# Order of loads and start of stores around the mixer's end in a decoder step

### What does this kernel compute?

```python
mod = (jax.nn.silu(c) @ w_ada + b_ada).reshape(B, 6, 1, D_MODEL)
sh1, sc1, g1, sh2, sc2, g2 = [mod[:, i] for i in range(6)]
h = x * (1 + sc1) + sh1
qa, ka, va, qb, kb, vb, ga, gb = jnp.split(h @ w_in, W_IN_SPLITS, axis=-1)
...
oa, ob, new_state = mixer(qa, ka, va, qb, kb, vb, pos)   # two attention branches, cached and new keys
merged = (jax.nn.sigmoid(ga) * (oa.reshape(B, S, DSA_OUT) @ w_pa)
          + jax.nn.sigmoid(gb) * (ob.reshape(B, S, MOBA_WIDTH) @ w_pb))
x = _layer_norm(ALPHA * x + g1 * (merged @ w_o), ln1_g, ln1_b)
# then a SwiGLU mixer with w_up, w_down; the new keys and values are outputs as well
```

### What was edited?

Mixer weight tile 8 is asked for before chunk 17. The first gate weights and the keys of batch 0 are asked for between chunks 17 and 18, the keys of batch 1 and the second gate weights between chunks 18 and 19. GpSimd waits for seven turned pieces of cached keys before it issues its stores of new keys and values.

```diff
         load_mix(7)
+        load_mix(8)
         load_start(17)
+        load_static(GATE0)
+        load_kv(0, 0)
         load_start(18)
-        load_mix(8)
+        load_kv(1, 0)
+        load_static(GATE0 + 1)
         load_start(19)
-        load_kv(0, 0)
-        load_kv(1, 0)
-        load_static(GATE0)
-        load_static(GATE0 + 1)
         sp.wait_ge(ada_used, 19)
         load_kv(2, 0)
...
         for kind, turned_to, done in ((0, k_tok, stored_k), (1, v_tok, stored_v)):
             pool.wait_ge(turned_to, 8)
+            pool.wait_ge(kt_turned, 7)
             for g in range(4):
```

### What did one profiled run look like?

How to read it: one execution, slowest core, us unless ns; L and a number is a source line. 1 busy time by engine, 2 the same in 40 slices (tenths; PEclk the granted TensorE clock), 3 DMA queues, 4 the chain that set the end, 5 groups by cost and what they waited for, 6 DMA issues and landing times.

```text
span 530.8 us, 10077 instructions
## 1 busy us (share of the span) xinstructions
PE 507.1 (96%) x3932; PEld 460.2 (87%) x3932; DVE 294.3 (55%) x564; ACT 223.5 (42%) x370; POOL 94.3 (18%) x137
## 2 busy tenths in 40 slices
PE   5899899999999999999999699999999999999997
PEld 3668789888778998986898499999999999999996
DVE  0555677758435453454976867553654444366344
ACT  1424443325435553447434464463444443333312
POOL 2000121126900000000433508651011100000000
PEclk9999999999998999998999999999999999999999
DMA  8999996496995820837243717599877744364102
GB/s 257 394 393 391 382 388 242 150 375 200 320 319 189 269 81 10 265 129 232 85 159 123 239 37 237 166 333 314 317 255 251 259 166 170 109 225 165 41 0 90
DMA packets 85437, 115.80 MB, mean 218 GB/s; under 512 B 3785, under 2 KB 67465, under 8 KB 84884
## 3 DMA queue, kind: packets, MB, share of 16 engines
q1 hardware_dynamic: 83572, 102.76, 57.1%
q0 software_dynamic: 1824, 12.47, 6.4%
HBM read 111.94 MB, written 13.57 MB: 236 GB/s over the span
## 4 chain that ended last, share of the span: by engine, by line
PE 76%; DMA 8%; SPq 6%; DVE 4%; ACT 3%; issue 2%; POOL 0%; ACTq 0%; DVEq 0%; POOLq 0%
PE psum L743 21%; PE psum L745 19%; PE psum L744 19%; DMA raw<-in_w_up 3%; PE psum L764 2%; SPq L565 2%; PE psum L916 2%; DMA ada_s<-in_w_ada 2%; SPq L583 2%; PE psum L1036 2%; DMA raw<-in_w_in 2%; PE psum L989 1%; ACT w_hi L496 1%; PE psum L1022 1%; PE psum L980 1%
## 5 line engine op out<-in xcount | busy, mean ns | idle before, releaser
L501 DVE TENSOR_TENSOR w_lo<-raw,w_hi 128x1024 fp32r<-128x1024 f32 (+1 forms) x120 | 146.7, 1226 | 151.5 <-ACT w_hi L496 151.3
L743 PE MATMUL psum<-act_hi,w_hi 128*128 128x288 f32 x736 | 223.0, 303 | 6.0 <-DVE act_lo L1841 3.6
L744 PE MATMUL psum<-act_lo,w_hi 128*128 128x288 f32 x736 | 217.8, 296 | 0.0
L745 PE MATMUL psum<-act_hi,w_lo 128*128 128x288 f32 x736 | 217.3, 295 | 0.0
L496 ACT ACTIVATE w_hi<-raw 128x1024 fp32r<-128x1024 f32 (+1 forms) x120 | 124.2, 1040 | 109.8 <-PE psum L745 87.9
L743 PEld LDWEIGHTS psum<-act_hi,w_hi 128*128 128x128 f32 x736 | 138.9, 189 | 20.3 <-issue 16.6
L745 PEld LDWEIGHTS psum<-act_hi,w_lo 128*128 128x128 f32 x736 | 139.2, 189 | 0.0
L744 PEld LDWEIGHTS psum<-act_lo,w_hi 128*128 128x128 f32 x736 | 139.1, 189 | 0.1
L743 PE MATMUL psum<-f_hi,w_hi 128*128 128x288 f32 x176 | 52.4, 298 | 0.6 <-DVE f_t L1878 0.6
L744 PE MATMUL psum<-f_lo,w_hi 128*128 128x288 f32 x176 | 51.9, 295 | 0.0
L745 PE MATMUL psum<-f_hi,w_lo 128*128 128x288 f32 x176 | 51.8, 294 | 0.0
(11 more groups left out here) (213 smaller groups left out, 588.0 us busy)
## 6 DMA issues: line engine op xcount, KB each, us to landing
raw<-in_w_up SPq DMA_DIRECT2D x22, 1024.0 KB, 5.9
ada_s<-in_w_ada SPq DMA_DIRECT2D x20, 1024.0 KB, 10.6
raw<-in_w_in SPq DMA_DIRECT2D x17, 1024.0 KB, 9.4
raw<-in_w_down SPq DMA_DIRECT2D x10, 1024.0 KB, 4.9
out<-in_cache_kv_a POOLq DMA_DIRECT2D x16, 504.0 KB, 7.0
raw<-in_w_ada SPq DMA_DIRECT2D x4, 1024.0 KB, 5.4
raw<-in_w_o SPq DMA_DIRECT2D x4, 1024.0 KB, 4.9
raw<-in_w_in SPq DMA_DIRECT2D x4, 768.0 KB, 11.6
```

The costliest lines, as they stand in the source:

```text
L501: nc.vector.tensor_tensor(part(w_lo, slot4, by_rows), raw_half(rslot, hh, by_rows), part(w_hi, slot4, by_rows).bitcast(F32), ALU.subtract) ...
L743: nc.tensor.matmul(out, hi_l, hi_r, start=start, stop=False, skip_group_check=True)
L744: nc.tensor.matmul(out, hi_l, lo_r, start=False, stop=False, skip_group_check=True)
L745: return nc.tensor.matmul(out, lo_l, hi_r, start=False, stop=stop, skip_group_check=True)
```

### How long did it take before?

| | before |
|---|---|
| median of 3 runs | 531.23 us (530.69 to 532.5) |
| profiled execution: time / span | 532.36 us / 530.8 us |
| TensorE busy | 507.1 us, 96% of the span |
| VectorE / ScalarE / GpSimd busy | 55% / 42% / 18% |
| granted TensorE clock, mean | 0.99 of full |
| HBM traffic | 236 GB/s over the span |

### What did the forecast say?

The prediction took TensorE to bound the kernel wherever the change acts. Its gains, 0.6 + 0.3 = 0.9 us at best, went with a forecast of 530.3 us, range 528.3 to 532.2.

### Did it help?

New time over old: 1.0075, so slower.

| | before | after |
|---|---|---|
| median of 33 runs each | 531.71 us (528.96 to 535.73) | 535.97 us (533.56 to 543.01) |
| ratio, after to before | | 1.0075, 95% interval 1.0056 to 1.0094 |
| profiled execution: time / span | 532.36 / 530.8 us | 536.31 / 534.7 us |
| TensorE busy | 507.1 us | 510.3 us |

The kernel became slower by about 4 us. The ratio compares fast runs; one run of the kernel after (543.01 us) counted as slow. First the windows of the kernel after: start and end, length, busy us of PE, PEld, DVE, ACT, POOL with their instructions, granted clock, DMA share, GB/s.

The account below looks back on a forecast made before the run.

Parts of the forecast that it names:

- Earlier gate weights give back 0.6 us: First gate weights, asked for behind chunk 17, land before ScalarE's split needs them; TensorE's 0.6 us modulation-row wait goes.
- The 0.3 us wait for the keys of batch 7 vanishes: Batch 7 keys, issued at about 142.8 us, meet a shorter queue, so TensorE's 0.3 us wait was expected to vanish.
- The sum of 0.9 us at best: Total predicted gain: 0.6 us from the modulation-row wait plus 0.3 us from the wait for batch 7 keys.
- All that earlier data can return is idle time of TensorE: Asking earlier, from 88 to 102 us, can return only TensorE's idle time, since it does not shorten a matmul.
- The clock dip at the last scores: Scores at 162.62 us, at mean clock 0.91, might lose the dip: 1.2 us or more back, chance one in four.
- The strongest way to end slower: Batch 7 keys share DMA with all stores, land some 2 us later; TensorE waits, ending about 533 us; slower overall 0.13.

### Why was the prediction wrong: an engine freed early started a long instruction ahead of a short one?

The forecast was 530.3 us; the kernel took 535.97, against 531.71 before, a ratio of 1.0075 (1.0056 to 1.0094). The main cause is a collision between GpSimd and VectorE that the new order of loads set up. GpSimd's 6.04 us multiply now starts at 124.63 us, ahead of VectorE's small add of the modulation row at 125.72 us. The add, which took 0.20 us before, takes 4.56 us and ends only when the multiply is all but done (130.28 and 130.67 us). TensorE waits 4.2 us for the copies behind it and then runs at half its clock until about 136.6 us, which costs about 3.0 us more. With the multiply made to wait for that add, and all else of the change kept, the kernel took 529.5 us, 0.9973 (0.9951 to 0.9994) of the kernel before. With the multiply moved up in the old kernel, and no load or store moved, the add took 4.79 us and the time was 1.0155 (1.0091 to 1.0219) of it.

Point by point:

- *Earlier gate weights give back 0.6 us, in which TensorE waited for ScalarE's modulation row.* Right: that wait is gone and TensorE is busy for all of 102 to 126 us, where it was idle for 0.56 us.
- *The 0.3 us wait for the keys of batch 7 vanishes.* It did in the trace of the changed kernel, but behind the new delay. With the collision taken away TensorE waited 1.3 us for keys at the same place, so this term was wrong. The sum of 0.9 us at best is near the 1.0 us between the medians of that kernel and the kernel before (529.5 and 530.51), but as far as the profiles show that is luck: from ScalarE's eviction at 101.07 us before (99.63 in that kernel), ahead of the stretch that the loads change, to TensorE's first scores of the prompt, its profile took 71.13 us and that of the kernel before 71.03.
- *All that earlier data can return is idle time of TensorE.* This is the step that failed. It counted the waits that early data takes away and put those that a freed engine can make at nothing, without a reason; they came to 4.2 us of waiting and about 3.0 us at the low clock. ScalarE no longer stood 4.84 us for the gate weights, so its eviction of the last rotated tile came at 116.99 us and not at 120.55, and GpSimd's chain behind that tile moved up by 4.3 us. VectorE's add hangs on TensorE's last half tile and moved up by 1.3 us only (0.54 us of both was there at 57 us already, ahead of the moved loads). The gap of 1.67 us between the add's end and the multiply's start became an overlap.
- *The clock dip at the last scores might go, if closing gaps upstream avoids it.* It went: 1.00 in the profile from 155 to 173 us, where it was 0.91. That closing gaps did it is not shown: it was 1.00 there too with the stores held alone and with the multiply moved up alone, where TensorE still waited 0.8 and 0.7 us for the modulation row; the 0.3 us wait for keys was absent in both. And a new dip, at 0.50 from 131.5 to 136 us, came ahead of it, after TensorE had stood idle.
- *The strongest way to end slower: the keys of batch 7 meet the stores.* Not what happened; holding the stores alone left the time at 0.9989 (0.9966 to 1.0013). With the loads moved alone, and the stores not held, the ratio was even 1.0164 (1.0101 to 1.0228): the collision was there too (the add took 4.54 us), and TensorE waited 2.6 us more for keys, whose transfer ran into the stores.

The profiles of before and after add up. From TensorE's first turn of new tokens to its first turn of cached keys went 5.40 us before (126.12 to 131.52) and 12.58 after (124.81 to 137.39), 7.18 more: 4.2 waiting and about 3.0 at the low clock. The stretch began 1.31 us earlier, 0.77 without the 0.54 that was there at 57 us. From there to the first scores of the prompt it took 40.58 us before (to 172.10) and 38.48 after (to 175.87), 2.10 less: the dip and the 0.3 us wait. That makes 7.18 - 0.77 - 2.10 = 4.31 us; the medians differ by 4.26.

The page "SBUF — State Buffer" of the Trainium skill, section "Who interferes with whom", states that VectorE and GpSimd share one pair of SBUF ports under an exclusive lock: a VectorE instruction with two inputs in SBUF contends with a GpSimd instruction that reads SBUF, and the one that starts second is blocked until the first ends. The traces agree. The add has two inputs in SBUF (`mod_t` and `lnp`) and took 4.54 to 4.79 us wherever the multiply had started first; it ended 0.39 to 0.40 us ahead of the multiply in all three. Copies and the reduction that read PSUM kept their 0.42 and 0.30 us while the multiply ran.

### What carries over to other kernels?

When a load comes earlier, follow the engine that waited for it: list what it releases sooner, down to the long instructions of other engines, and see which short instruction of the critical path those will now overlap. Here the long GpSimd instruction over SBUF belonged behind the short VectorE instruction that TensorE waits for, and one wait on a semaphore that was already there took the loss away (529.5 us). An engine that looks busy may be blocked, so compare an instruction's length with that of the same line elsewhere in the trace.

### What did the runs show of the hardware?

The blocked time appears in the profile as busy time of the add (4.56 us at 125.72 us), not as a wait: neither the waits of TensorE nor those of VectorE from 90 to 140 us name GpSimd. GpSimd loses too when VectorE is first: before, its rotary multiply, 0.81 us after the change, stretched to 1.54 us at 121.02 us, while VectorE's split of weights (two inputs in SBUF, 1.23 us from 120.68 us) ran.

An idle stretch of TensorE cost more than its length. The 4.2 us wait in the changed kernel was followed by a granted clock of 0.50, so that a pair of transposes took 0.63 us where 0.38 is usual, and the two together cost 7.2 us. The page "TensorE: Matmul & The Clock Gate" of the Trainium skill, section "Part 1: The HAM clock gate", tells of a half-rate clock after idle time; this case's windows agree, at 0.50. A shorter wait stood ahead of a fall too: with the multiply held, a wait of 1.3 us that ended at 150.14 us was followed by 0.50 from 152 to 154 us. And in the kernel before the clock fell to 0.50 from 164 to 166 us with no wait of TensorE above 0.6 us from 90 us to there; that fall stays unexplained.
